# Rebuilding the last stage of a decoder block: which engine makes the remainders, where a norm weight is applied, and the order of the last square roots

**Profile.** How to read it: one execution, slowest core, us unless ns; L and a number is a source line. 1 busy time by engine, 2 the same in 40 slices (tenths; PEclk the granted TensorE clock), 3 DMA queues, 4 the chain that set the end, 5 groups by cost and what they waited for, 6 DMA issues and landing times.

```text
span 1172.0 us, 13439 instructions
## 1 busy us (share of the span) xinstructions
PE 1123.3 (96%) x5541; PEld 499.5 (43%) x5541; DVE 267.2 (23%) x545; ACT 176.2 (15%) x283; POOL 50.8 (4%) x56
## 2 busy tenths in 40 slices
PE   9999999999999999999999999999999999999986
PEld 8999845333333333333333333333333333333345
DVE  4745113111111111111111111111111111111154
ACT  4446203000000000000000000000000000000045
POOL 0160020000000000000000000000000000000021
PEclk9999999999999999999999999999999999999989
DMA  8654875898999999999999999999999999999950
GB/s 263 193 172 170 346 266 200 326 430 323 428 428 429 428 428 429 427 426 429 427 429 428 426 428 429 427 428 427 428 428 429 427 429 426 428 428 428 427 238 37
DMA packets 51646, 437.88 MB, mean 374 GB/s; under 512 B 5125, under 2 KB 21001, under 8 KB 24713
## 3 DMA queue, kind: packets, MB, share of 16 engines
q1 hardware_dynamic: 50680, 434.18, 89.4%
q0 software_dynamic: 944, 3.41, 0.8%
HBM read 436.52 MB, written 1.05 MB: 373 GB/s over the span
## 4 chain that ended last, share of the span: by engine, by line
PE 53%; DMA 42%; DVE 2%; ACT 2%; issue 0%; SPq 0%; POOL 0%; DVEq 0%; POOLq 0%; ACTq 0%
DMA ring<-in_exp_w 41%; PE bank L1302 21%; PE bank L1336 8%; PE bank L1031 7%; PE bank L1289 2%; PE bank L1239 2%; PE bank L1268 2%; PE bank L1193 2%; PE bank L1161 1%; PE bank L1150 1%; PE bank L1246 1%; DMA stream<-in_w_out 1%; PE bank L1220 1%; PE bank L1005 1%; ACT work L639 1%; DVE hn L951 1%
## 5 line engine op out<-in xcount | busy, mean ns | idle before, releaser
L1302 PE MATMUL bank<-ring,work 128*64 128x512 f32 x1408 | 311.8, 593 | 21.5 <-DMA ring<-in_exp_w 21.5
L1336 PE MATMUL bank<-ring,work 128*64 128x512 f32 x1024 | 227.7, 597 | 6.3 <-ACT work L639 6.3
L1302 PEld LDWEIGHTS bank<-ring,work 128*64 128x64 f32 x1408 | 99.3, 137 | 228.6 <-issue 184.4
L635 ACT ACTIVATE work<-work 128x512 f32<-128x512 f32 x32 | 20.2, 630 | 765.8 <-DVE work L917 765.8
L1336 PEld LDWEIGHTS bank<-ring,work 128*64 128x64 f32 x1024 | 70.9, 137 | 141.1 <-issue 128.6
L1302 PE MATMUL bank<-stream,work 128*64 128x512 f32 x512 | 112.6, 592 | 0.0
L926 DVE COPY work<-bank 128x512 f32<-128x512 f32 x32 | 22.1, 692 | 302.0 <-PE bank L1336 302.0
L914 DVE COPY work<-ident 128x64 f32 (+1 forms) x32 | 6.2, 195 | 347.9 <-PE bank L1302 347.9
L1031 PE MATMUL bank<-parts 128*128 128x256 f32 x672 | 81.4, 283 | 0.0
L1031 PEld LDWEIGHTS bank<-parts 128*128 128x128 f32 x672 | 80.8, 192 | 0.7 <-issue 0.7
L1302 PEld LDWEIGHTS bank<-stream,work 128*64 128x64 f32 x512 | 36.8, 137 | 73.1 <-issue 73.1
(11 more groups left out here) (203 smaller groups left out, 708.4 us busy)
## 6 DMA issues: line engine op xcount, KB each, us to landing
ring<-in_exp_w SPq DMA_DIRECT2D x144, 2048.0 KB, 22.3
stream<-in_exp_w SPq DMA_DIRECT2D x32, 2048.0 KB, 27.6
work<-in_exp_w SPq DMA_DIRECT2D x16, 1024.0 KB, 33.9
ring<-in_exp_w SPq DMA_DIRECT2D x16, 1024.0 KB, 25.4
stream<-in_w_in SPq DMA_DIRECT2D x15, 1024.0 KB, 8.0
stream<-in_w_out SPq DMA_DIRECT2D x2, 2048.0 KB, 8.5
stream<-in_ple_gate_w SPq DMA_DIRECT2D x2, 2048.0 KB, 23.3
stream<-in_w_branch_pool SPq DMA_DIRECT2D x1, 2048.0 KB, 9.6
```

The lines of the kernel that those rows point to most:

```text
L635: a.activation(sigm, lin, ACT.Sigmoid, scale=1.702).then_inc(sig_ready, 1)
L1302: last = mm(ps[q * SLOT:(q + 1) * SLOT, :], xgT[:, k % 4, k // 4, :], rows[:, n * HALF:(n + 1) * HALF], start=False, stop=(k == KD - 1), s ...
L1336: last = mm(y_ps[q * SLOT:(q + 1) * SLOT, :], actT[:, k % 4, k // 4, :], w2u[:, k % 2, q * HALF:(q + 1) * HALF], start=(k == 0), stop=(k = ...
```

**Old kernel.**

| what | value |
| --- | --- |
| median of 3 runs | 1176.23 us (1174.24 to 1178.58) |
| the profiled execution, its time | 1173.71 us |
| its span | 1172.0 us |
| PE busy | 1123.3 us (96%) |
| DVE busy | 267.2 us (23%) |
| ACT busy | 176.2 us (15%) |
| POOL busy | 50.8 us (4%) |

**Computes.**

```python
def _rmsnorm(x, g):
    xf = x.astype(jnp.float32)
    y = xf * lax.rsqrt(jnp.mean(xf * xf, axis=-1, keepdims=True) + RMS_EPS)
    return (y * g.astype(jnp.float32)).astype(x.dtype)
...
        x = x + (g_pool * y_pool + g_attn * y_attn) @ w_out[i]
        h2 = _rmsnorm(x, norm2_g[i])
        x = x + _moe(h2, router_w[i], router_b[i], exp_w1[i], exp_b1[i], exp_w2[i], exp_b2[i])
        hp = _rmsnorm(x, ple_norm_g[i])
        x = x + jax.nn.sigmoid(hp @ ple_gate_w[i]) * (p[i].astype(x.dtype) @ ple_proj_w[i])
    return _rmsnorm(x, final_g)
```

**Change tried.** The norm weight is loaded as a column per partition (`gain3_col`) and is multiplied into the gate weights as their two parts are made, so the residual `x_sb` itself is transposed, not its product with the weight. POOL takes no part: DVE makes all eight low parts, with one multiply and subtract each. ACT may begin the high parts when the last expert's first matrix has been used, not its second. The low parts for tile 1's half of the contraction are all made ahead of the adds x2c and x2d. PE gets small products whose result is not used (`stay_busy`), and finishes tile 0's gates ahead of the transposes of tile 1. The square root of the last norm for tile 0 is taken next to that of tile 1, after the last sigmoid. In the expert loop the copy of an expert's output stands at the start of the next expert's code on DVE.

```diff
@@ -499,15 +496,12 @@
             g.memset(pos[:, :, MAXIT:MAXIT + 1], -1.0)
             g.memset(gate[:, :, MAXIT:MAXIT + 1], 0.0).then_inc(*tell("pool", "endcol"))
             pool.wait_ge(*done("dve", "h23"))
-            g.dma_start(gain[:, :], ple_norm_g[0].partition_broadcast(P)).then_inc(gain3_in, 16)
+            g.dma_start(gain3_col[:, :].rearrange("p (q c) -> p q c", q=2),
+                        ple_norm_g[0].rearrange("(q p c) -> p q c", q=2, c=4)).then_inc(gain3_in, 16)
             pool.wait_ge(*done("pe", "ppj3"))
             g.dma_start(b2_halves[1], exp_b2[0, :, HALF:D]).then_inc(b2_high_in, 16)
             pool.wait_ge(*done("pe", "b2"))
             g.dma_start(final_gain, final_g.partition_broadcast(P)).then_inc(final_in, 16)
-            for k in range(1, KD, 2):
-                pool.wait_ge(*done("act", f"gate_round{k}"))
-                g.tensor_tensor(gate_parts[1][:, k, :], wide[:, k, :], gate_parts[0][:, k, :].bitcast(f32), ALU.subtract)\
-                    .then_inc(*tell("pool", f"gate_rest{k}"))
 
         @block.scalar
         def _(act):
@@ -649,12 +643,15 @@
                     expert(act.snap(j * 2 + parity + 1), act.snap(j * 2 + parity + 2))
 
 
-            act.wait_ge(ring_used[NRING - 1], act.snap(n_pairs * 2))
+            act.wait_ge(ring_used[KD - 1], act.snap(n_pairs * 2))
+            act.wait_ge(gain3_in, 16)
             for t in range(NT):
                 act.wait_ge(plew_in[t], 16)
                 for k in range(4 * t, 4 * t + 4):
-                    a.activation(gate_parts[0][:, k, :], wide[:, k, :], ACT.Copy).then_inc(*tell("act", f"gate_round{k}"))
+                    a.activation(gate_parts[0][:, k, :], wide[:, k, :], ACT.Copy, scale=gain3_col[:, k:k + 1])\
+                        .then_inc(*tell("act", f"gate_round{k}"))
                 if t == 0:
+                    act.wait_ge(ring_used[NRING - 1], act.snap(n_pairs * 2))
                     for i in range(2):
                         evacuate_turned(3, i, hp_parts[0], i)
             for t in range(NT):
@@ -664,24 +661,24 @@
 
                 act.wait_ge(*done("dve", f"x2{'bd'[t]}"))
                 norm_stats(3, t, sgate[:, 2 * t:2 * t + 2, :].rearrange("p b n -> p (b n)"))
+            def mean_square_root(t):
+                act.wait_ge(*done("dve", f"sum{t}"))
+                a.activation(rstd[:, t:t + 1], ss[:, t:t + 1], ACT.Sqrt, bias=eps[:, :], scale=1.0 / D)\
+                    .then_inc(*tell("act", f"stdf{t}"))
+
+            act.wait_ge(*done("dve", "rstd31"))
+            act.wait_ge(*done("pe", "hT33"))
             for i in range(4):
-                if i == 0:
-                    act.wait_ge(*done("dve", "rstd31"))
                 evacuate(f"pg{i}", sgate[:, i, :], bank[4 + i][:, :], ACT.Sigmoid, scale=gate_rstd[:, i // 2:i // 2 + 1])\
                     .then_inc(*tell("act", f"sgp{i}"))
                 if i == 3:
                     a.activation(small[:, 0:1], eps[:, :], ACT.Sqrt).then_inc(*tell("act", "root_c"))
-
-                act.wait_ge(*done("pe", "hT33"))
+                    mean_square_root(0)
                 act.wait_ge(*done("dve", f"x3{i}"))
                 half = slice((i % 2) * HALF, (i % 2 + 1) * HALF)
                 a.activation(hn[:, i // 2, half], x_sb[:, i // 2, half], ACT.Square, accum_out=half_ss[:, i:i + 1])\
                     .then_inc(*tell("act", f"sqf{i}"))
-                if i % 2:
-                    t = i // 2
-                    act.wait_ge(*done("dve", f"sum{t}"))
-                    a.activation(rstd[:, t:t + 1], ss[:, t:t + 1], ACT.Sqrt, bias=eps[:, :], scale=1.0 / D)\
-                        .then_inc(*tell("act", f"stdf{t}"))
+            mean_square_root(1)
 
         @block.vector
         def _(dve):
@@ -892,10 +889,14 @@
             dve.wait_ge(*done("dve", "osum"))
             v.tensor_scalar(pairs[:, :], small[:, 1:2], float(E // 2), None, ALU.add).then_inc(*tell("dve", "pairs"))
 
+            def keep_y(turn):
+                dve.wait_ge(ring_used[NRING - 1], turn)
+                v.tensor_copy(y_sb, y_ps).then_inc(y_ready, 1)
+
             def expert(turn, last_turn, it, e_next):
 
                 if last_turn is not None:
-
+                    keep_y(last_turn)
                     dve.wait_ge(gsel_turned, last_turn)
                     v.tensor_copy(gselT, xg_ps[:, 0:S]).then_inc(gselT_ready, 1)
 
@@ -922,9 +923,6 @@
                 dve.wait_ge(prod_ready, turn)
                 dve.wait_ge(sig_ready, turn)
                 v.tensor_tensor(act_rows, up, sigm, ALU.mult).then_inc(act_ready, 1)
-                dve.wait_ge(ring_used[NRING - 1], turn)
-                v.tensor_copy(y_sb, y_ps).then_inc(y_ready, 1)
-
             expert(1, None, 0, 1)
             expert(2, 1, 1, 2)
             dve.wait_ge(*done("dve", "pairs"))
@@ -933,13 +931,16 @@
                 for parity in range(2):
                     it, turn = dve.snap(j * 2 + parity), dve.snap(j * 2 + parity + 1)
                     expert(turn, it, it, turn & (E - 1))
-            dve.wait_ge(gsel_turned, dve.snap(n_pairs * 2))
+            n_it = dve.snap(n_pairs * 2)
+            keep_y(n_it)
+            dve.wait_ge(gsel_turned, n_it)
             v.tensor_copy(gselT, xg_ps[:, 0:S]).then_inc(gselT_ready, 1)
 
             def gate_remainder(k):
 
                 dve.wait_ge(*done("act", f"gate_round{k}"))
-                v.tensor_tensor(gate_parts[1][:, k, :], wide[:, k, :], gate_parts[0][:, k, :].bitcast(f32), ALU.subtract)\
+                v.scalar_tensor_tensor(gate_parts[1][:, k, :], wide[:, k, :], gain3_col[:, k:k + 1],
+                                       gate_parts[0][:, k, :].bitcast(f32), ALU.mult, ALU.subtract)\
                     .then_inc(*tell("dve", f"gate_rest{k}"))
 
             def rows(i):
@@ -947,8 +948,6 @@
                 t, half = i // 2, slice((i % 2) * HALF, (i % 2 + 1) * HALF)
                 dve.wait_ge(*done("pe", f"moe{t}"))
                 v.tensor_tensor(x_sb[:, t, half], x_sb[:, t, half], acc[i][:, :], ALU.add).then_inc(*tell("dve", f"x2{'abcd'[i]}"))
-                dve.wait_ge(*done("dve", f"x2{'abcd'[i]}"))
-                v.tensor_tensor(hn[:, t, half], x_sb[:, t, half], gain[:, half], ALU.mult).then_inc(*tell("dve", f"h3{i}"))
 
             def rows_remainder(i):
 
@@ -961,36 +960,49 @@
             gate_remainder(0)
             rows(0)
             rows(1)
+            gate_remainder(1)
             rows_remainder(0)
             gate_remainder(2)
             rows_remainder(1)
+            for k in range(3, KD):
+                gate_remainder(k)
             rows(2)
-            gate_remainder(4)
             rows(3)
-            gate_remainder(6)
             rows_remainder(2)
             rows_remainder(3)
             for t in range(NT):
                 dve.wait_ge(*done("act", f"std3{t}"))
                 v.reciprocal(gate_rstd[:, t:t + 1], rstd[:, t:t + 1]).then_inc(*tell("dve", f"rstd3{t}"))
-            dve.wait_ge(final_in, 16)
-            for i in range(4):
+            def gated_embedding(i):
                 t, half = i // 2, slice((i % 2) * HALF, (i % 2 + 1) * HALF)
                 dve.wait_ge(*done("act", f"sgp{i}"))
                 v.tensor_tensor(sgate[:, i, :], sgate[:, i, :], ppj[:, t, half], ALU.mult).then_inc(*tell("dve", f"pl{i}"))
                 dve.wait_ge(*done("dve", f"pl{i}"))
                 v.tensor_tensor(x_sb[:, t, half], x_sb[:, t, half], sgate[:, i, :], ALU.add).then_inc(*tell("dve", f"x3{i}"))
-                if i % 2:
-                    dve.wait_ge(*done("act", f"sqf{i}"))
-                    v.tensor_tensor(ss[:, t:t + 1], half_ss[:, i - 1:i], half_ss[:, i:i + 1], ALU.add)\
-                        .then_inc(*tell("dve", f"sum{t}"))
-                    dve.wait_ge(*done("act", f"stdf{t}"))
-                    v.reciprocal(rstd[:, t:t + 1], rstd[:, t:t + 1]).then_inc(*tell("dve", f"rstdf{t}"))
-                    dve.wait_ge(*done("dve", f"rstdf{t}"))
-                    for n in range(2):
-                        half = slice(n * HALF, (n + 1) * HALF)
-                        v.scalar_tensor_tensor(hn[:, t, half], x_sb[:, t, half], rstd[:, t:t + 1], final_gain[:, half],
-                                               ALU.mult, ALU.mult).then_inc(*tell("dve", f"out{t}{n}"))
+
+            def sum_squares(t):
+                dve.wait_ge(*done("act", f"sqf{2 * t + 1}"))
+                v.tensor_tensor(ss[:, t:t + 1], half_ss[:, 2 * t:2 * t + 1], half_ss[:, 2 * t + 1:2 * t + 2], ALU.add)\
+                    .then_inc(*tell("dve", f"sum{t}"))
+
+            def final_rows(t):
+                dve.wait_ge(*done("act", f"stdf{t}"))
+                v.reciprocal(rstd[:, t:t + 1], rstd[:, t:t + 1]).then_inc(*tell("dve", f"rstdf{t}"))
+                dve.wait_ge(*done("dve", f"rstdf{t}"))
+                for n in range(2):
+                    half = slice(n * HALF, (n + 1) * HALF)
```

(44 more changed lines are left out.)

**Estimate beforehand.** Only the 44 us behind the last expert's last matmul could move, with DVE the limit there. Tile 1's products win 4.5 us, the last sigmoid's 1.3 us is given back: 4.4 us in all, 1171.8 us, between 1168.5 and 1175.5.

**Outcome.** New time over old: 0.9964, so close to no change.

The changed kernel takes 1171.63 us (median of 8 runs, 1169.42 to 1173.14) against 1174.89 us (median of 8, 1172.01 to 1178.58): a ratio of 0.9964, with a 95% interval of 0.995 to 0.9979. The ratio is taken over all the runs and is not the quotient of the two medians, which differ by 3.3 us (0.28%). Either way the kernel is faster by 0.3 to 0.4%, some 3 to 4 us, which is clear of zero and within 0.5% as forecast.

The account below looks back on a forecast made before the run.

Parts of the forecast that it names:

- a saving of 4.4 us: Whole stretch behind the last expert's last matmul: last scaling ends near 1165.2, store lands near 1167.6, 4.4 us less in all.
- The multiply by the norm weight: On DVE ahead of the first gate product: takes 2.13 us while GpSimd works, 0.69 us without it, twice over.
- The first gate product: Started at 1136.44 before; without the multiplies, the DVE chain ahead of it was to end near 1133.4.
- the limit up to the last low part: DVE after the first gate product's chain: seven more steps, five whole remainders at 1.22 us each, ending near 1141.4.
- tile 0's gates done 17.2 us into the tail: PE: tile 0's gates end near 1144.9, transposes near 1146, so tile 1's gates can begin near 1147.5.
- Tile 1's 48 gate products: PE's last stretch: 0.23 us each, 11.1 us together, ending near 1158.6 against 1163.1 before, 4.5 us won.
- The last sigmoid: On ACT: came 1.3 us after its product because ACT was late; now it should follow at once.
- the square roots behind it: Tail's end: table load and root of 1.5 us, tile 0's root and scalings (1.42 us) give the sigmoid's gain back.
- The filler products: PE in the first gate products, clock 0.50 before: should hold it up, but hide little more as DVE is the limit.
- The fear that the clock would stay at half: Thinner PE work halves the clock through tile 1's 48 products: adds 11 us, ends near 1183 us; slower had chance 0.06.

**Why the time fell by 0.4% and no more, and where the forecast held.**

The main cause is GpSimd. It made four of the eight low parts of the gate weights (what rounding leaves of them), and while one of its instructions read SBUF, a VectorE instruction with two SBUF inputs that came meanwhile waited for its end: a multiply of 0.69 us took 2.13, a low part of 1.22 us took 3.42. The kernel before with GpSimd left out of this work, and nothing else changed, has a tail (from the end of the last expert's last product to the end) of 41.8 us against 44.3; the whole change has 40.7. So 2.6 of 3.6 us come from there. The times say the same more roughly: a ratio of 0.9981 (0.9967 to 0.9995) for this part alone. The whole change moved the median from 1174.89 to 1171.63 us, ratio 0.9964 (0.995 to 0.9979). It could not move much more: only 44 of 1172 us lie in the part that was changed.

- The forecast was 1171.8 us, with a saving of 4.4 us, within 0.5%. Measured: 1171.63 us, and 3.6 us less tail. That the time came out within 0.2 us is partly luck: the forecast took 4.4 us off 1176.2, the median of three runs of the kernel before, and the median of eight runs is 1.3 us lower, which makes up for the saving that fell short.
- The multiply by the norm weight was said to take 2.13 us only because GpSimd works beside it, and 0.69 without. Right, and it is the cause. The first gate product was forecast 5.7 us into the tail and came at 6.25. The miss is the filler products: without them it came at 5.44.
- VectorE was said to be the limit up to the last low part, with tile 0's gates done 17.2 us into the tail. The last low part ended where it was forecast (13.6 us in; the forecast counts five whole low parts behind the first gate product, but its sum of 8.0 us is right for the six that there are). The gates ended 18.05 us in. From 8.9 us on PE ran 39 products back to back in 9.14 us, so it was PE that was the limit: 4.4 us of products were still to run when the last low part was ready, and the forecast left 3.5 us for them. This puts tile 1's gates at 20.5 us instead of 19.8.
- Tile 1's 48 gate products were said to be on the path, with 4.5 us won there. They started 3.8 and ended 3.7 us earlier, which is where the saving fell short. And before the change they were not on the path: the chain of waits ran from tile 1's transposes over ScalarE, through its sigmoids, squares and two table loads, and the last sigmoid stood 1.3 us after the last product. Only now does it run over the products. The forecast counted these 1.3 us apart, so this did not spoil its sum.
- The last sigmoid was to follow its product at once, and the square roots behind it to give that back. Right in sum: from PE's last product to the end it is 8.9 us before and 9.0 after. The terms were not. Up to the end of the last scalings the forecast gave back 1.5 us, and it put a table load among the causes, which stood behind the last sigmoid before as well. The traces give back 1.0 us there; what is new in that stretch is tile 0's root (0.28 us) and its two scalings (1.41 us). Another 0.37 us are lost behind the start of the last scalings, which nobody forecast, so the sum is in part luck. And the new order is no even trade for the kernel as it now is: with the roots apart again the tail is 41.7 us instead of 40.7, since the last sigmoid then comes 2.1 us after the last product. It gains 1.0 us.
- The filler products were to hold the clock up, but to hide little more. They gained nothing, and cost 0.5 us by the tails. Before, the granted clock was at 0.50, 1.2 GHz, from 1134.0 to about 1140.8 us: PE had idled 2.1 us for one multiply (to 1132.90) and idled again from 1133.65, for the next, when it fell. In the changed kernel without any fillers, with waits of 1.05 and 0.65 us around its first gate products, it stays at 1.00, 2.4 GHz. Short waits alone do not explain that, as in the kernel before with GpSimd left out it fell to 0.50 after waits of 0.70, 0.58 and 0.99 us. Holding it up was worth nothing: the kernel before with the fillers alone kept 1.00 where it had been low, and its tail was 45.1 us, not below 44.3, for the last low part on VectorE set the end of tile 0's gates, and the clock fell later instead, in tile 1's transposes (1.91 us instead of 1.12).
- The fear that the clock would stay at half through tile 1's products (about 1183 us) did not come true: those 48 took 11.20 us, 0.233 each.

The parts don't add up freely. Putting GpSimd back into the changed kernel costs 1.3 us, not 2.6, because the adds that now stand ahead of the first product have one input in a PSUM bank and do not wait. Two parts of the change give time away: the fillers 0.5 us, and the order that finishes tile 0's gates ahead of tile 1's transposes 1.1 us (with the transposes first the tail was 39.6 us, in one run). These figures are differences of tails of one trace each. What the folded weight, the earlier start of the high parts and the new order of the low parts gained was not run apart. Nor was the copy that moved within the expert loop: less their tails the two medians differ by 0.4 us, so no gain or loss of it shows, but with an interval of 2.5 to 5.9 us for the whole saving one of 1 us would stay hidden.

**What to carry to other kernels.**

Before giving GpSimd a share of VectorE's work, look at which VectorE instructions near it read two SBUF operands: the helper's instructions are waited for to their end, and four low parts on VectorE at 1.2 us were cheaper than four on GpSimd. Read the chain of waits of the kernel before first: an engine that is 100% busy in a stretch need not be what the end hangs on, and order the work so that the step which the next engine needs (here the transposes) goes ahead of products that no one waits for yet. Fill an engine to hold its clock only if the products at the low clock are waited for.

**What the runs showed of the hardware.**

- A VectorE instruction with two SBUF inputs that came while GpSimd ran a two-input instruction ended 0.54 to 0.55 us (128x512) or 1.08 to 1.09 us (128x1024) after the end of GpSimd's, whatever was left of it. The other way round GpSimd was held too: a part took 2.4 us when no such VectorE instruction was running at its start, and 2.5 to 3.5 us when one was.
- A VectorE add (128x512) with one input in a PSUM bank took 0.67 us beside GpSimd, and 0.68 alone.
- A table load took 1.28 us each time, and the activation behind it started 0.01 to 0.02 us later. "ScalarE: Activation LUTs" in the Trainium skill, under "What ACT_TABLE_LOAD costs", states 1283 ns for the load, which agrees, and some 1380 ns of drain with it; here the root before it, the load and the sigmoid follow one another with no such gap, so the measured price of a switch is 1.3 us.
- From the start of the last two scalings to the end of the span it was 3.9 us in the three kernels in which GpSimd makes low parts, and 4.25 to 4.28 us in the five in which it doesn't, with stores that land 2.0 us after their issue in both. This gives back 0.37 us of the gain. What it is was not found.
